# A decoder layer on eight cores: x's rows made on the chip from its transposed tiles

**Profiler page.** The page is one execution under the profiler, slowest core; times in us unless marked ns, Lnnn a source line. Parts: engine busy times, 40 slices in busy tenths (PEclk is TensorE's granted clock), DMA queues, the critical chain, the costliest instruction groups (busy, mean ns, idle before and its releaser), DMA issues.

```text
span 643.5 us, 6379 instructions; the slowest of 8 cores (641.3 to 643.5 us)
## 1 busy us (share of the span) xinstructions
PE 542.0 (84%) x2696; PEld 270.0 (42%) x2696; DVE 171.5 (27%) x290; ACT 169.2 (26%) x249; POOL 2.6 (0%) x13
## 2 busy tenths in 40 slices
PE   8999999999999999999999986666666666666665
PEld 7876666545695788633333321111111111111111
DVE  3996888443445622122100000000000000000001
ACT  4964987546427534211000000000000000000001
POOL 1000000000000000000000000000000000000000
PEclk9999999999999999999999999999999999999999
DMA  8999986899999999999999999999999999999994
GB/s 243 345 333 342 336 299 197 256 302 339 331 345 343 342 333 324 305 339 341 342 345 342 332 338 344 345 340 340 324 345 342 344 345 334 332 348 337 344 337 142
DMA packets 30013, 208.12 MB, mean 323 GB/s; under 512 B 3728, under 2 KB 3744, under 8 KB 5280
## 3 DMA queue, kind: packets, MB, share of 16 engines
q1 hardware_dynamic: 29408, 207.12, 95.8%
q10 hardware_dynamic: 576, 0.59, 0.3%
HBM read 207.17 MB, written 0.52 MB: 323 GB/s over the span
## 4 chain that ended last, share of the span: by engine, by line
PE 49%; DMA 45%; DVE 2%; ACT 2%; issue 0%; SPq 0%; DVEq 0%; ACTq 0%
DMA ring<-w_in_ffn 21%; DMA ring<-w_down 11%; DMA late<-w_in_ffn 10%; PE z_ps L735 6%; PE z_ps L445 5%; PE z_ps L447 5%; PE z_ps L446 5%; PE bank L509 4%; PE bank L613 4%; PE bank L445 3%; PE bank L735 3%; PE bank L447 3%; PE bank L446 3%; PE bank L602 3%; PE bank L488 2%; PE bank L533 2%
## 5 line engine op out<-in xcount | busy, mean ns | idle before, releaser
L735 PE MATMUL z_ps<-ring,own 128*64 128x512 f32 x400 | 94.3, 601 | 35.0 <-DMA ring<-w_in_ffn 35.0
L735 PEld LDWEIGHTS z_ps<-ring,own 128*64 128x64 f32 x400 | 25.8, 136 | 98.8 <-DMA ring<-w_in_ffn 55.2
L735 PE MATMUL z_ps<-late,own 128*64 128x512 f32 x200 | 47.4, 601 | 14.3 <-DMA late<-w_in_ffn 14.3
L1065 ACT ACTIVATE silu_sb<-z_ps 128x256 f32<-128x256 f32 x6 | 2.3, 383 | 171.8 <-PE z_ps L516 171.8
L613 PE MATMUL bank<-ring,h_sb 128*64 128x512 f32 x128 | 30.7, 602 | 15.8 <-DMA ring<-w_down 15.8
L613 PE MATMUL bank<-late,h_sb 128*64 128x512 f32 x136 | 32.3, 601 | 12.1 <-DMA late<-w_down 11.2
L1065 ACT ACTIVATE silu_sb<-bank 128x256 f32<-128x256 f32 x5 | 1.9, 383 | 152.7 <-PE bank L516 152.7
L445 PE MATMUL z_ps<-act,wx_hi 128*128 128x512 f32 x96 | 39.4, 410 | 0.5 <-DVE act L1097 0.5
L447 PE MATMUL z_ps<-act,wx_lo 128*128 128x512 f32 x96 | 37.5, 390 | 0.0
L446 PE MATMUL z_ps<-act,wx_hi 128*128 128x512 f32 x96 | 37.4, 390 | 0.0
L1441 DVE TENSOR_SCALAR q_sb<-z_ps,stat 128x512 f32<-128x512 f32 x10 | 7.5, 751 | 93.2 <-PE z_ps L735 93.2
(11 more groups left out here) (222 smaller groups left out, 799.8 us busy)
## 6 DMA issues: line engine op xcount, KB each, us to landing
ring<-w_in_ffn SPq DMA_DIRECT2D x56, 1024.0 KB, 33.0
late<-w_in_ffn SPq DMA_DIRECT2D x26, 1024.0 KB, 33.0
late<-w_down SPq DMA_DIRECT2D x17, 1024.0 KB, 34.0
ring<-w_down SPq DMA_DIRECT2D x16, 1024.0 KB, 33.1
ring<-w_out_rows SPq DMA_DIRECT2D x11, 1024.0 KB, 11.1
wide<-w_down SPq DMA_DIRECT2D x10, 1024.0 KB, 32.4
ring<-w_q SPq DMA_DIRECT2D x8, 1024.0 KB, 27.6
ring<-w_g SPq DMA_DIRECT2D x8, 1024.0 KB, 19.7
```

The lines of the kernel that those rows point to most:

```text
L735: mm = pe.matmul(ps[hp * OWN:(hp + 1) * OWN, :], lhs[:, kt, :], chunk("gu", 8 * i + n)[:, at:at + NC], start=first and kt == 0, stop=last ...
```

**Old kernel.**

- time, median of 2 runs: 645.96 us (645.42 to 646.50)
- the profiled execution's own time: 645.25 us
- its span, slowest core: 643.5 us (cores 641.3 to 643.5)
- TensorE busy: 542.0 us (84%)
- VectorE, ScalarE busy: 171.5 us (27%), 169.2 us (26%)
- main DMA queue: 207.12 MB, 95.8% of 16 engines' span
- chain that ended last: TensorE 49%, DMA 45%, VectorE 2%, ScalarE 2%
- granted TensorE clock, by core: 0.990 to 0.999

**Reference program.**

```python
D_MODEL, SEQ, N_ATTN_HEADS, HEAD_DIM, D_FF = 2048, 512, 8, 128, 5632

def reference(x, ...):
    hn = rmsnorm(x, pre_mix_norm)
    proj = hn @ w_in                              # q, k, v, x_lru, g_lru, 1024 columns each
    # stick-breaking attention (8 heads): weights from z = q.k, summed over the later keys
    y_attn = weights @ v
    y_lru = rg_lru(conv(x_lru), ...) * gelu(g_lru)
    y = concat([rmsnorm(y_attn), rmsnorm(y_lru)])
    x = x + rmsnorm(y @ w_out)
    hn = rmsnorm(x, pre_ffn_norm)
    f = (silu(hn @ w_gate) * (hn @ w_up)) @ w_down
    return x + rmsnorm(f)
```

**Change tried.** x's rows are no longer an input, and their four chunks are not loaded. When `scores` has ended with a k tile, VectorE adds its rounded part and rest into one half of their own place (`x_sum`), TensorE turns the four 128 x 128 blocks (`turn_x`), and ScalarE copies them as rows into a half of `late`'s places 0, 2, 4 and 6 (`rows_part`). `weighted` reads them there. These four places are released to the loads when the rows in them have been split, and places 1, 3 and 5 when their tiles have been turned. As `act` has the gain in it, `uT` is copied without it. The turning of g moves from k step 5 to 7 and to another bank, and the estimated times behind the scores move by 6 us.

```diff
-    Z_START, U_START = 160, 223
+    Z_START, U_START = 160, 229
...
-    use("xn", [0], U_START + 5.4, 1)
-    use("xn", [1], U_START + 18, 1)
     for n in range(8):
...
         use("v", [n], U_START + 1 + 6.35 * n, 6.3)
-        if n in (1, 3):
-            use("xn", [2 + n // 2], U_START + 24.4 + 6.3 * n, 1)
...
         for n in range(8):
-            first_free[RING + n] = (z_step, 2 * (n + 1)) if n < 7 else (u_made, KT)
-            free_at.append(Z_START + (3.5, 12.5, 17.5, 26, 30.5, 35, 39.5)[n] if n < 7 else U_START + 49.5)
+            if n % 2 == 0:
+                first_free[RING + n] = (xn_split, 2 * n + 4)
+                free_at.append(U_START + 5.4 + 6.3 * n)
+            else:
+                first_free[RING + n] = (rows_turned, 2 * n + 2) if n < 7 else (u_made, KT)
+                free_at.append(Z_START + (19, 33.5, 44.5)[n // 2] if n < 7 else U_START + 49.5)
...
-        def xn_chunk(kt):
-            return chunk("xn", kt // 4).rearrange("p (b n) -> p b n", b=TB)[:, :, kt % 4 * P:(kt % 4 + 1) * P]
+        def x_whole(kt):
+            return late[:, kt // 2, kt % 2 * 2 * SEQ:(kt % 2 * 2 + 1) * SEQ]
+        def x_rows(kt):
+            return late[:, kt // 4 * 2, kt % 4 * SEQ:(kt % 4 + 1) * SEQ]
...
 # TensorE
+            def turn_x(kt):
+                pe.wait_ge(x_summed, kt + 1)
+                if kt:
+                    pe.wait_ge(x_rows_made, kt)
+                turn(bank[7], x_whole(kt), TB, rows_turned)
...
             for kt in range(KT):
                 if kt + 1 < KT:
                     turn_wide(kt + 1)
+                if kt >= 2:
+                    turn_x(kt - 2)
                 scores(kt)
...
-                if kt == 5:
+                if kt == 7:
                     pe.wait_ge(gelu_ready, 1)
-                    turn(bank[7], g_sb, HH, g_turned)
+                    pe.wait_ge(wide_out_a, 8)
+                    turn(bank[4], g_sb, HH, g_turned)
+            turn_x(KT - 2)
             pe.wait_ge(yl_ready, 1)
             for n in range(HEADS, 2 * HEADS):
                 if n == 2 * HEADS - 2:
                     suffix()
+                    turn_x(KT - 1)
                 rows_out("out", yT[:, n, :], n, bank[5:7], n == HEADS, n == 2 * HEADS - 1)
...
 # ScalarE
             def wq_part(kt):
...
+                if kt >= 3:
+                    rows_part(kt - 3)
+            def rows_part(kt):
+                act.wait_ge(rows_turned, kt + 1)
+                nc.scalar.activation(x_rows(kt), bank[7], ACT.Copy).then_inc(x_rows_made, 1)
...
             for n, cols in enumerate(halves):
                 act.wait_ge(soft_ready, n + 1)
                 copy_high(soft_hi[:, cols], soft[:, cols], soft_high)
+                if n == 0:
+                    rows_part(KT - 2)
             xn_part(0)
             nc.scalar.activation(stat[:, 29:30], rstd_own, ACT.Exp)
+            rows_part(KT - 1)
             xn_part(1)
...
-                copy_high(by_row(uT[kt % 2]), by_head(bank[3 + kt % 2]), u_out, scale=in_gain[:, kt:kt + 1])
+                copy_high(by_row(uT[kt % 2]), by_head(bank[3 + kt % 2]), u_out)
...
 # VectorE
             def wq_rest(kt):
...
+                if kt >= 2:
+                    x_sum(kt - 2)
+            def x_sum(kt):
+                dve.wait_ge(z_step, kt + 1)
+                nc.vector.tensor_tensor(x_whole(kt), act_hi[:, kt, :].bitcast(F32), act_lo[:, kt, :].bitcast(F32), ALU.add)\
+                    .then_inc(x_summed, 1)
...
+            x_sum(KT - 2)
...
             dve.wait_ge(z_step, KT)
...
+            x_sum(KT - 1)
             dve.wait_ge(z_out, TB)
```

More of the change, by code:

```diff
@@ L43, in __call__, with decoder_layer @@
         self.engine.wait_ge(self.semaphore, self.count)
-def decoder_layer(nc, xT, x_rows, x_own, valid, col_gains, row_gains, lru_params, gate_w, w_x, w_q, w_k, w_g,
+def decoder_layer(nc, xT, x_own, valid, col_gains, row_gains, lru_params, gate_w, w_x, w_q, w_k, w_g,
                   w_v, w_out, w_in_ffn, w_down, out):
@@ L93, in decoder_layer @@
     use("k", range(2, 4), 153.5, 1.9)
-    Z_START, U_START = 160, 223
+    Z_START, U_START = 160, 229
     use("k", range(4, 6), Z_START + 5.5, 2)
-    use("k", range(6, 8), Z_START + 19, 2)
-    use("out", range(9, 14), Z_START + 47.2, 1.75)
-    use("out", range(14, 16), Z_START + 58, 1.75)
-    use("xn", [0], U_START + 5.4, 1)
-    use("xn", [1], U_START + 18, 1)
+    use("k", range(6, 8), Z_START + 21, 2)
+    use("out", range(9, 14), Z_START + 53.5, 1.75)
+    use("out", range(14, 16), Z_START + 64.5, 1.75)
     for n in range(8):
         if n == 3:
-            use("out", [8], Z_START + 45.5, 1.75)
+            use("out", [8], Z_START + 51.5, 1.75)
         use("v", [n], U_START + 1 + 6.35 * n, 6.3)
-        if n in (1, 3):
-            use("xn", [2 + n // 2], U_START + 24.4 + 6.3 * n, 1)
     use("out", range(8), U_START + 52, 1.75)
@@ L114, in decoder_layer @@
     IN_BETWEEN = ("out", 2)
-    source = {"wx": w_x, "xT": xT, "q": w_q, "k": w_k, "g": w_g, "xn": x_rows, "v": w_v, "out": w_out, "gates": gate_w,
+    source = {"wx": w_x, "xT": xT, "q": w_q, "k": w_k, "g": w_g, "v": w_v, "out": w_out, "gates": gate_w,
               "gu": w_in_ffn, "down": w_down}
@@ L246, in decoder_layer @@
         x_out = sem("x_out")
+        x_summed = sem("x_summed")
+        rows_turned = sem("rows_turned")
+        x_rows_made = sem("x_rows_made")
         xc_ready = sem("xc_ready")
@@ L348, in decoder_layer @@
             kind, n = key
-            if kind in ("wx", "xT", "xn", "k", "gates"):
-                freed[key] = {"wx": (wx_split, 4 * n + 4), "xT": (sum_sq_made, 4 * (n + 1)), "xn": (xn_split, 4 * n + 4),
+            if kind in ("wx", "xT", "k", "gates"):
+                freed[key] = {"wx": (wx_split, 4 * n + 4), "xT": (sum_sq_made, 4 * (n + 1)),
                               "k": (wide_made, 2 * (n + 1)), "gates": (gates_ready, HEADS)}[kind]
@@ L380, in wx_quarter, with xn_rows @@
             return chunk("wx", i)[:, at * (CHUNK // 4):(at + 1) * (CHUNK // 4)]
-        def xn_chunk(kt):
-            return chunk("xn", kt // 4).rearrange("p (b n) -> p b n", b=TB)[:, :, kt % 4 * P:(kt % 4 + 1) * P]
+        def x_whole(kt):
+            return late[:, kt // 2, kt % 2 * 2 * SEQ:(kt % 2 * 2 + 1) * SEQ]
+        def x_rows(kt):
+            return late[:, kt // 4 * 2, kt % 4 * SEQ:(kt % 4 + 1) * SEQ]
+        def xn_rows(kt):
+            return x_rows(kt).rearrange("p (b n) -> p b n", b=TB)
         QUARTERS = [4 * n + q for q in range(4) for n in range(4)] + list(range(16, 4 * HEADS))
@@ L693, in _ @@
                     queries_wide(1)
-                if kt == 5:
-                    pe.wait_ge(gelu_ready, 1)
-                    turn(bank[7], g_sb, HH, g_turned)
                 if kt in (2, 6):
                     queries_wide(2 + kt // 4)
+                if kt == 7:
+                    pe.wait_ge(gelu_ready, 1)
+                    pe.wait_ge(wide_out_a, 8)
+                    turn(bank[4], g_sb, HH, g_turned)
+            turn_x(KT - 2)
             pe.wait_ge(yl_ready, 1)
@@ L990, in _ @@
                     wide_part(3)
+            rows_part(KT - 3)
             nc.scalar.activation(stat[:, 29:30], rstd_own, ACT.Exp)
@@ L1007, in xn_part @@
             def xn_part(kt):
-                if kt % 4 == 0:
-                    await_chunk(act, "xn", kt // 4)
+                act.wait_ge(x_rows_made, kt + 1)
                 if kt >= 2:
                     act.wait_ge(u_made, kt - 1)
-                copy_high(xn_hi[kt % 2], xn_chunk(kt), xn_high)
+                copy_high(xn_hi[kt % 2], xn_rows(kt), xn_high)
             act.wait_ge(chunk_used, out_8_used)
@@ L1280, in _ @@
             wide_rest(3)
+            wq_rest(8)
+            wq_rest(9)
             dve.wait_ge(wide_made, 4 * HH)
@@ L1286, in _ @@
                                          h_own[:, :, :].rearrange("p (h c) n -> p h c n", h=2),
-                                         bank[7].rearrange("p (c h n) -> p h c n", c=HH, h=2), ALU.mult))
+                                         bank[4].rearrange("p (c h n) -> p h c n", c=HH, h=2), ALU.mult))
             nc.vector.tensor_tensor(yl, y_raw, y_gain[:, HEADS:2 * HEADS].unsqueeze(2)
                                     .broadcast_to([P, HEADS, OWN]), ALU.mult).then_inc(yl_ready, 1)
-            for kt in range(8, KT):
+            for kt in range(10, KT):
                 wq_rest(kt)
+            x_sum(KT - 2)
             def xn_rest(kt):
                 dve.wait_ge(xn_high, kt + 1)
-                rest(xn_lo[kt % 2], xn_chunk(kt), xn_hi[kt % 2], xn_split)
+                rest(xn_lo[kt % 2], xn_rows(kt), xn_hi[kt % 2], xn_split)
             dve.wait_ge(z_step, KT)
@@ L1532 @@
     }
-    order = ["xT", "x_rows", "x_own", "valid", "col_gains", "row_gains", "lru_params", "gate_w", "w_x", "w_q", "w_k",
+    order = ["xT", "x_own", "valid", "col_gains", "row_gains", "lru_params", "gate_w", "w_x", "w_q", "w_k",
```

(3 more changed lines are left out.)

**Predicted.** Transfers set the end while the queue never runs dry, but TensorE releases the slots: 7 us later, less 4 us of slack, adds 3 us to 646.0, about 649; predicted 648.5 us, 80% range 643.5 to 653.5.

**Effect.** The edit cost 2.0% of the run time.

The changed kernel is slower: the ratio to the kernel before is 1.0198, with a 95% interval of 1.0181 to 1.0216. On the 645.6 us of before that is 12.8 us more (11.7 to 13.9). The profiled execution took 657.42 us, and its span is 655.7 us where it was 643.5. (The median of all 11 executions, 678.9 us, holds some in which the cores of a die ran at a lower clock; the ratio leaves them out.)

A forecast was written before the change was run, and what follows sets the result against it.

The forecast's parts named there:

- The sign and the mechanism: Whole kernel: 3 us slower, because later loads wait for ring slots that TensorE releases later; within 2% was given 0.92.
- how late TensorE comes: Slot releases up to about 280 us: they come 6 to 8 us later, taken as 7 us.
- the reserve in the queue: Tightest loads, near 256 to 260 us: at most 5.5 us of queue ahead, 4 us after transfer start, subtracted as slack.
- The turnings: TensorE's k steps: sixteen added turnings of x at 0.35 us each, 5.6 us.
- 1 to 2 us more: Some of TensorE's waits and the stretch between scores and suffix sums: 1 to 2 us beyond the turnings.
- What the four loads bring: Before 180 us: 4.19 MB less, 12.3 us of transfer, which turn into an idle queue as later loads cannot go earlier.
- The strongest way to the other side: Whole kernel: slots come free early enough, transfers stay continuous, all 12.3 us are saved, 634 us; no separate chance given.

**Why the prediction was wrong.**

The prediction gave 648.5 us and a range to 653.5; the kernel took 12.8 us more than before (ratio 1.0198, 1.0181 to 1.0216), about 658 us. The sign and the mechanism were forecast: x's rows fall out of the transfers, yet the loads behind them wait for slots that TensorE releases, and TensorE comes later. Two terms of its sum were mis-sized: how late TensorE comes (7 us in the sum, 11.6 measured), and the reserve in the queue that was taken off it (4 us in the sum, about 0.5 measured).

**The main cause** is TensorE's lateness. At the end of the weighted rows it is 11.6 us behind the kernel before (median of the cores), and the loads that wait for slots behind it are issued about that much later (on core 2 the first of seven into the ring at 292.2 us and not at 281.0). The prediction had 6 to 8 us. By its parts:

- *The turnings.* The prediction had 0.35 us for one turning and 5.6 us for sixteen. A k step grew from 2.37 to 2.81 us, so a turning that is added costs 0.44 us and sixteen cost 7.0. With the 16 turnings added to the kernel before, and no other work, TensorE is 6.7 us late and the time grows by 5.6 us (3.7 to 7.4). The 0.35 us was the distance from the start of a turning to the start of the product behind it, which is not how much the whole step grows.
- *The stretch between scores and weighted rows.* The prediction had "1 to 2 us more" for that stretch and all other waits of TensorE. This is the step that failed: it was 4.9 us (11.6 less the 6.7 of the turnings). The last turning of x stands behind the suffix sums; ScalarE waits 3.07 us for it with the copy, the split of the second tile of rows stands behind the copy, VectorE's rest of that split behind it, and the weights, which TensorE waits for, behind that rest. TensorE waits 1.57, 0.77 and 0.40 us, and on half of the cores its granted clock then falls to 0.50 (1.2 GHz) for about 3 us. With this one turning moved ahead of the suffix sums the waits are gone, the clock stays at 1.00, and the kernel is 7.7 us slower than before instead of 12.8. With the waits filled with small turnings the clock stays at 1.00 too, and 10.3 us remain. So the order of one instruction cost 4 to 5 us: by the lateness of TensorE 4.2 us, of which 3.0 by the wait and 1.2 by the clock (1.1 to 1.5 us on the cores where it fell). The interval of the times with the waits filled (6.9 to 13.6 us) touches both others, so this split rests on the traces. The Trainium skill, "TensorE: Matmul & The Clock Gate", Part 1, has the array's clock gated to 1.2 GHz by lack of activity and given back when work goes on; the trace agrees, with a granted clock of 0.84 and 0.50 from 226 to 230 us and 1.00 from 232 us on.

**What the four loads bring.** The prediction had at most 5.5 us of queue ahead of the tightest loads, and by an estimate 4. This was subtracted from the lateness, and it is nearly nothing; this step failed too. With the four loads cut to a thirty-second of their size in the kernel before, and no work added, the time falls by 0.5 us, and by no more than 1.9. The saved 12 us became pauses, most of them from 150 to 200 us. The reserve was read on one core from the time between issue and landing at 250 to 262 us, 9.0 and 8.6 us. On another core of the same execution these loads landed 6.5 and 5.6 us after issue, and a load into an almost empty queue takes 5.0 to 5.1 us in the changed kernel, so that about half a microsecond of queue stood ahead there. On four of the eight cores the DMA engines were busy for only 0.85 to 0.90 of the time from 260 to 265 us already in the kernel before: there the queue had run dry, and what is saved ahead of such a place is lost in it. With the loads cut this share is 0.78 to 0.90 on all eight. The Trainium skill, "DMA: Bandwidth & Descriptors", "Anatomy of one DMA", fits a transfer of another issuing path as 2.0 us and its bytes at 436 GB/s, by an estimate 4.4 us for 1 MB; the shortest measured here, 5.0 us, is a little longer. Why the kernel before moved only 321 GB/s from 250 to 290 us on a core whose DMA engines were busy all the time (share 1.00) was not tried.

**The sum as it came out:** 6.7 us for the turnings, 0.7 for what VectorE and ScalarE add beside them (7.4 with the last turning moved), 3.0 for the wait and 1.2 for the clock make 11.6 us at the weighted rows; minus about 0.5 for the loads. The measured 12.8 us (11.7 to 13.9) is 1.7 us more than that (0.6 to 2.8), which no run explains. The median span of the cores grew by only 11.7 us in the profiled executions, so that a part of it may lie in how far the slowest core stands behind the others. The additions and copies alone, with nothing turned, made TensorE 2.3 us late; most of that is hidden when the turnings are there.

**The strongest way to the other side**, continuous transfers and 634 us, has no part in it: with the loads cut and nothing added, the transfers paused from about 155 us on.

**What to carry to other kernels.**

Bytes taken off a saturated queue save time only if the loads behind them can be issued sooner. Look at what releases their slots, and look for the place where the queue runs dry, on every core and not on one: here the time from issue to landing at that place was 5.6 us on one core and 8.6 on another. A kernel with the loads merely cut small gives the answer in one run. Cost an added instruction by how much the whole step grows, and when a helper's work is threaded into a chain between two engines, follow each engine's own order: a copy that is needed late but stands early holds up everything behind it.

**What the runs showed of the hardware.**

Behind waits of 1.57, 0.77 and 0.40 us of TensorE its granted clock fell to 0.50 on four of the eight cores, while on the other four, with the same order of work and waits of the same length, it stayed at 1.00 (14.5 against 15.6 to 16.0 us for the same stretch). So the same pauses cost 1.1 to 1.5 us on some cores and nothing on others; what decides it was not shown, and the slowest core sets the time. Twenty-five turnings of a constant in these gaps kept the clock at 1.00 on all eight from 222 to 234 us. A 1 MB load into a queue that is almost empty landed 5.0 to 5.1 us after issue, with all eight cores at work.
